# Expert pipeline in units of 512 gate and 512 up columns, with split combining and a quartered end

**Trace summary.** How to read it: one execution, slowest core, us unless ns; L and a number is a source line. 1 busy time by engine, 2 the same in 40 slices (tenths; PEclk the granted TensorE clock), 3 DMA queues, 4 the chain that set the end, 5 groups by cost and what they waited for, 6 DMA issues and landing times.

```text
span 2051.6 us, 28065 instructions
## 1 busy us (share of the span) xinstructions
PE 1958.6 (95%) x9742; PEld 1579.9 (77%) x9742; DVE 1453.2 (71%) x1440; ACT 1163.0 (57%) x1068; POOL 46.4 (2%) x46
## 2 busy tenths in 40 slices
PE   4999999999999999889999999999999999999995
PEld 2778777777888888677788787887878878788784
DVE  4353744354454546578888888888888888888884
ACT  3132433354334445457677677776767767677773
POOL 0000120000000012000000000000000000000000
PEclk8999999999999999999999999999999999999998
DMA  9652688868653442479999999999999999999992
GB/s 324 223 177 84 235 303 279 279 212 287 226 165 122 165 151 56 164 238 367 317 355 367 314 367 317 365 367 315 367 315 367 366 315 366 314 368 367 322 367 78
DMA packets 419995, 566.80 MB, mean 276 GB/s; under 512 B 33378, under 2 KB 337184, under 8 KB 419936
## 3 DMA queue, kind: packets, MB, share of 16 engines
q1 hardware_dynamic: 418720, 561.95, 80.9%
q0 software_dynamic: 1216, 4.02, 0.5%
HBM read 560.87 MB, written 5.04 MB: 276 GB/s over the span
## 4 chain that ended last, share of the span: by engine, by line
PE 88%; DVE 4%; DMA 2%; issue 2%; ACT 2%; DVEq 1%; SPq 1%; ACTq 0%
PE pg L1407 17%; PE pg L1409 17%; PE pg L1408 17%; PE py L1407 9%; PE py L1409 8%; PE py L1408 8%; PE turn_mix L1395 2%; PE py L1759 2%; PE turn_mix L1702 2%; PE py L1788 2%; DMA raw_gu<-in_we_up_dram 1%; PE turn_mix L1495 1%; DVE lo_gu L850 1%; PE turn_mix L1402 1%; PE py L1715 1%
## 5 line engine op out<-in xcount | busy, mean ns | idle before, releaser
L850 DVE TENSOR_TENSOR lo_gu<-raw_gu,hi_gu 128x2048 fp32r<-128x2048 f32 x330 | 754.6, 2291 | 288.9 <-ACT hi_gu L517 284.2
L517 ACT ACTIVATE hi_gu<-raw_gu 128x2048 fp32r<-128x2048 f32 x330 | 629.2, 1911 | 141.4 <-DMA raw_gu<-in_w_ff_up_dram 71.2
L1407 PE MATMUL pg<-hi_gu,a_hi 128*128 128x512 f32 x1368 | 551.6, 403 | 7.1 <-DVE a_lo L900 2.9
L1409 PE MATMUL pg<-lo_gu,a_hi 128*128 128x512 f32 x1368 | 535.8, 392 | 0.0
L1408 PE MATMUL pg<-hi_gu,a_lo 128*128 128x512 f32 x1368 | 534.3, 391 | 0.0
L858 DVE TENSOR_TENSOR lo_d<-raw_d,hi_d 128x2048 fp32r<-128x2048 f32 x148 | 339.7, 2295 | 27.9 <-ACT hi_d L532 25.6
L532 ACT ACTIVATE hi_d<-raw_d 128x2048 fp32r<-128x2048 f32 x148 | 283.2, 1914 | 73.3 <-PE py L1409 72.9
L1407 PEld LDWEIGHTS pg<-hi_gu,a_hi 128*128 128x128 f32 x1368 | 257.4, 188 | 71.1 <-issue 19.3
L1409 PEld LDWEIGHTS pg<-lo_gu,a_hi 128*128 128x128 f32 x1368 | 257.1, 188 | 55.4
L1408 PEld LDWEIGHTS pg<-hi_gu,a_lo 128*128 128x128 f32 x1368 | 257.9, 189 | 51.2 <-issue 1.9
L1407 PE MATMUL py<-hi_d,hT 128*128 128x512 f32 x680 | 270.0, 397 | 14.4 <-DVE hT L964 14.4
(11 more groups left out here) (248 smaller groups left out, 1739.7 us busy)
## 6 DMA issues: line engine op xcount, KB each, us to landing
raw_gu<-in_we_gate_dram SPq DMA_DIRECT2D x252, 512.0 KB, 7.6
raw_gu<-in_we_up_dram SPq DMA_DIRECT2D x252, 512.0 KB, 8.7
raw_d<-in_we_down_dram SPq DMA_DIRECT2D x126, 1024.0 KB, 6.8
raw_gu<-in_w_mod_dram SPq DMA_DIRECT2D x96, 512.0 KB, 5.7
raw_gu<-in_w_ff_gate_dram SPq DMA_DIRECT2D x44, 512.0 KB, 7.5
raw_gu<-in_w_ff_up_dram SPq DMA_DIRECT2D x44, 512.0 KB, 8.6
raw_d<-in_w_ff_down_dram SPq DMA_DIRECT2D x22, 1024.0 KB, 10.2
raw_gu<-in_w_qkv_dram SPq DMA_DIRECT2D x40, 512.0 KB, 4.8
```

What stands on the lines that cost most here:

```text
L517: act.activation(dst[:, 4 * h:4 * h + 4, :], raw_gu[:, u.raw_slot, 4 * h:4 * h + 4, :], ACT.Copy).then_inc(gu_hi, 1)
L850: dve.tensor_tensor(lo_[:, k, :], raw_gu[:, u.raw_slot, k, :], hi_[:, k, :].bitcast(F32), ALU.subtract).then_inc(gu_lo, 1)
L1407: pe.matmul(dst, a[0], b[0], start=first, stop=False)
L1409: return pe.matmul(dst, a[0], b[1], start=False, stop=last)
```

**Old kernel.**

| what | value |
|---|---|
| time, median of 3 runs | 2055.7 us (2052.89 to 2056.26) |
| the profiled execution's own time | 2053.41 us |
| its span | 2051.6 us |
| TensorE busy | 1958.6 us, 95% |
| VectorE busy | 1453.2 us, 71% |
| ScalarE busy | 1163.0 us, 57% |
| mean DMA rate | 276 GB/s |
| share of the chain that ended last on TensorE | 88% |
| mean granted TensorE clock | 0.989 |

**Computes.**

```python
# 16 heads of 64; softmax over the local window and all context keys together
p = softmax(concat([s_loc, s_ctx]));  y = p_loc @ v_win + p_ctx @ vc          # neighbourhood attention
h_lat = h_lat + m_lat[:, 2] * (y @ w_out_na)
f = modulate(rmsnorm(h_lat, g_ffn), m_lat[:, 3], m_lat[:, 4])
comb = one_hot(top_2(f @ w_router)) * softmax(top_2 values)                     # 2 of 8 experts
out = sum_e comb[:, e] * ((silu(f @ we_gate[e]) * (f @ we_up[e])) @ we_down[e]) # 1024 -> 3584 -> 1024
return rmsnorm(h_lat + m_lat[:, 5] * out, g_final)
```

**Change tried.** A unit of the experts now holds 512 columns of gate or of up, not 256 of each, so a row of a load is 2 KB instead of 1 KB. Two units make a pair: gate goes to one PSUM bank, up to the other, and the hidden tile is 512 wide. The down products of a pair run one pair later, across the border of two jobs; the queue loads in that order, and the rest of a job (its result, combination, the next picks, gather and modulation) is spread over fixed pairs of the next. The one-hot columns no longer carry the gates; they are float32r, the result is split into high and low part, and VectorE multiplies by the gate as it accumulates. In attention the probabilities are transposed as they are; products of the broadcast reciprocals with the identity give a second row tile, by which VectorE multiplies the outputs. In the last job the old sum is scaled and added to the residual early, and the last result runs in halves of columns and four quarters up to the squares of the final norm. The router weights move to a shared buffer and are loaded later.

```diff
+            ge = we_gate[0].rearrange("e (k p) (j c) -> e j p k c", p=P, c=UC)
+            ue = we_up[0].rearrange("e (k p) (j c) -> e j p k c", p=P, c=UC)
             de = we_down[0].rearrange("e (j f p) n -> e j p f n", p=P, f=2)
-            def load_expert(j, e):
-                load_step(gu1(0, j), d1(j, 0), ge[e, 0], ue[e, 0], de[e, 0])
-                with sp.Fori(0, (STEPSE - 1) // 2) as i:
-                    for k in (1, 2):
-                        load_step(gu1(k, j, i), d1(j, k, i), ge[e, i * 2 + k], ue[e, i * 2 + k], de[e, i * 2 + k])
-                k = STEPSE - 1
-                load_step(gu1(k, j), d1(j, k), ge[e, k], ue[e, k], de[e, k])
-            with sp.Fori(0, NE) as j:
-                load_expert(j, j)
+            def load_down(u, src):
+                sp.wait_ge(d_lo, u.before + C)
+                sp.dma_start(raw_d[:, u.slot, :, :], src).then_inc(d_land[u.slot], 16)
+            def load_main(j, e):
+                with sp.Fori(0, PAIRS - 1) as i:
+                    for k in (2, 3):
+                        load_cols(gu1(k, j, i), (ge, ue)[k % 2][e, i + 1])
+                        load_down(d1(j, k - 2, i), de[e, i * 2 + (k - 2)])
+            def load_cross(j, e_next, e_cur):
+                for k in range(2):
+                    load_cols(gu1(STEPSE + k, j), (ge, ue)[k][e_next, 0])
+                    load_down(d1(j, STEPSE - 2 + k), de[e_cur, STEPSE - 2 + k])
+            for k in range(2):
+                load_cols(gu1(k, 0), (ge, ue)[k][0, 0])
...
             def weights(u):
                 n = 2 * (u % 2)
                 dve.wait_ge(t_e, C + 2 * u + 2)
-                dve.reciprocal(rinv[:, n:n + 2], total[:, n:n + 2])
-                dve.drain()
-                for h in range(2):
-                    ins = dve.tensor_scalar(diag[:, u % 2, h, :], ident[:, :], rinv[:, n + h:n + h + 1], None, ALU.mult)
-                ins.then_inc(t_dg, 1)
+                dve.reciprocal(rinv[:, 2 * (u % 4):2 * (u % 4) + 2], total[:, n:n + 2]).then_inc(t_ri, 1)
...
+            def outs_rows(i):
+                dve.wait_ge(t_pv, C + 2 * i + 2)
+                bank = py[:, 2 + i % 2, :]
+                dve.tensor_copy(o_sb[:, i % 2, :], bank[:, T:2 * T])
+                dve.drain()
+                dve.tensor_tensor(o_sb[:, i % 2, :], bank[:, 0:T], o_sb[:, i % 2, :], ALU.mult).then_inc(o_row, 1)
...
             def accumulate(j, tt):
                 dve.wait_ge(j_comb, j * 2 + (C + tt + 1))
-                dve.tensor_tensor(acc[:, tt, :], acc[:, tt, :], py[:, 0:2, :].rearrange("p a n -> p (a n)"), ALU.add).then_inc(j_acc, 1)
...
+            def multiplied(j, s):
+                dve.wait_ge(f_sil, j * PAIRS + (C + FF0 + s + 1))
+                dve.wait_ge(gu_used, gu1(2 * s + 1, j).n + (C + 1))
+                dve.tensor_tensor(hid, pg[:, 1, :], hid, ALU.mult).then_inc(f_h, 1)
+            def pair(j, s, first, last):
+                if s or not first:
+                    lo(gu1(2 * s + 1, j))
+                if s == 1 and not first:
+                    dve.wait_ge(j_yhi, j + C)
+                    dve.tensor_tensor(y_lo, py[:, 2:4, :].rearrange("p a n -> p (a n)"), y_hi.bitcast(F32),
+                                      ALU.subtract).then_inc(j_ylo, 1)
+                if s or not first:
+                    turned_lo(j, s - 1)
+                    lo_down(d1(j, 2 * s - 1))
+                if s in (2, 3) and not first:
+                    accumulate(j - 1, s - 2)
+                if s == 4:
+                    gates_back(j)
+                    if not last:
+                        picks(j + 1)
+                if s == 4 and last:
+                    dve.drain()
+                    dve.tensor_tensor(acc[:, :, :], acc[:, :, :], mrow[:, None, :].to_broadcast([P, TT, D]), ALU.mult)
+                    dve.drain()
+                if s == 5:
+                    if last:
+                        dve.tensor_tensor(h_all[:, 1, :, :], h_all[:, 1, :, :], acc[:, :, :], ALU.add)
+                    else:
+                        modulated(j + 1)
+                if s < PAIRS - 1 or not last:
+                    lo(gu1(2 * s + 2, j))
+                if s < PAIRS - 1:
+                    if s or not first:
+                        lo_down(d1(j, 2 * s))
+                    multiplied(j, s)
+                else:
+                    multiplied(j, s)
+                    if not last:
+                        gathered_lo(j + 1)
+                    lo_down(d1(j, 2 * s))
+            def job(j, first=False, last=False):
+                for s in range(PAIRS):
+                    pair(j, s, first, last)
...
+            turned_lo(final, PAIRS - 1)
+            lo_down(d1(final, STEPSE - 1))
+            for nh in range(2):
+                cols_ = slice(nh * 512, nh * 512 + 512)
+                dve.wait_ge(l_y, C + nh + 1)
+                dve.tensor_tensor(yrow[:, cols_], py[:, 2 + nh, :], mrow[:, cols_], ALU.mult).then_inc(l_row, 1)
+                dve.wait_ge(j_yhi, final + (C + nh + 1))
+                dve.tensor_tensor(y_lo[:, cols_], yrow[:, cols_], y_hi[:, cols_].bitcast(F32), ALU.subtract).then_inc(j_ylo, 1)
+            for n in range(4):
+                nh, tt = n // 2, n % 2
+                cols_ = slice(nh * 512, nh * 512 + 512)
+                dve.wait_ge(l_comb, C + n + 1)
+                dve.scalar_tensor_tensor(out=h_all[:, 1, tt, cols_], in0=(py[:, 0, :], py[:, 1, :], pg[:, 0, :], pg[:, 1, :])[n],
+                                         scalar=jobs[:, 4 + tt, bass.ds(final, 1)], in1=h_all[:, 1, tt, cols_],
+                                         op0=ALU.mult, op1=ALU.add).then_inc(l_res, 1)
...
-                pe.wait_ge(t_dg, C + u + 1)
                 for h in range(2):
+                    pe.wait_ge(t_e, C + 2 * u + h + 1)
                     if u:
                         pe.wait_ge(*((t_ptA, C + u), (t_ptB, C + u))[h])
                     for kt in range(4):
-                        mm = pe.matmul((ptr, pm)[h][:, kt * P:kt * P + P], prob[u % 2][:, h, kt * P:kt * P + P], diag[:, u % 2, h, :],
-                                       start=True, stop=True)
+                        mm = pe.transpose((ptr, pm)[h][:, kt * P:kt * P + P], prob[u % 2][:, h, kt * P:kt * P + P], ident[:, :])
...
+                pe.wait_ge(t_ri, C + u + 1)
+                for h in range(2):
+                    d, n = slice(HD * h, HD * h + HD), 2 * (u % 4) + h
+                    pe.matmul(py[d, 2 + i % 2, T + (u % 2) * P:T + (u % 2) * P + P], rinv[:, n:n + 1].to_broadcast([P, HD]), ident[:, :],
+                              start=True, stop=True)
...
+            def up(j, k, part):
+                u = gu1(k, j)
+                pe.wait_ge(gu_lo, u.n * 2 + (C + part + 1))
+                if k == 0:
+                    pe.wait_ge(j_lo, j * 2 + (C + part + 1))
                 if part == 0:
-                    pe.wait_ge(f_h, q0 + (C - 1))
-                u = gu1(0, j)
-                pe.wait_ge(gu_lo, u.n * 2 + (C + part + 1))
-                pe.wait_ge(j_lo, j * 2 + (C + part + 1))
-                mm = products(u, 0, part)
+                    pe.wait_ge((f_sil, f_h)[k % 2], j * PAIRS + (C + FF0 + k // 2))
+                for kt in range(4 * part, 4 * part + 4):
+                    mm = three(pg[:, k % 2, :], (ag_hi[:, kt, :], ag_lo[:, kt, :]), wcols(u, kt, 0, UC), kt == 0, kt == KD - 1)
                 if part == 1:
                     mm.then_inc(gu_used, 1)
+            def turn_hidden(j, s):
+                pe.wait_ge(f_h, j * PAIRS + (C + FF0 + s + 1))
+                pe.wait_ge(f_lo, j * PAIRS + (C + FF0 + s))
+                for c_ in range(4):
+                    mm = pe.transpose(ptr[:, c_ * P:c_ * P + P], hid[:, c_ * P:c_ * P + P], ident[:, :])
+                mm.then_inc(f_tr, 1)
+            def down(j, k, nh):
+                u = d1(j, k)
+                for f in range(2):
+                    c_ = 2 * (k % 2) + f
+                    mm = three(py[:, 2 + nh, :], (hE_hi[:, c_ * P:c_ * P + P], hE_lo[:, c_ * P:c_ * P + P]),
+                               (hi_d[:, u.slot, f, nh * 512:nh * 512 + 512], lo_d[:, u.slot, f, nh * 512:nh * 512 + 512]),
+                               k == 0 and f == 0, k % STEPSE == STEPSE - 1 and f == 1)
+                return mm
+            def down_ready(j, k):
+                pe.wait_ge(f_lo, j * PAIRS + (C + FF0 + k // 2 + 1))
+                pe.wait_ge(d_lo, d1(j, k).n + (C + 1))
+            def down_unit(j, k):
+                down_ready(j, k)
+                for nh in range(2):
+                    mm = down(j, k, nh)
+                mm.then_inc(d_used, 1)
...
             def combine(j, tt):
                 if tt == 0:
-                    pe.wait_ge(j_ysb, j + (C + 1))
+                    pe.wait_ge(j_ylo, j + (C + 1))
+                    pe.wait_ge(j_back, j + (C + 1))
                 else:
                     pe.wait_ge(j_acc, j * 2 + (C + 1))
                 for nh in range(2):
```

(229 more changed lines are left out.)

102 lines of the change are left out of this document (32 added, 70 removed).

**Forecast.** The prediction took TensorE to bound the expert stage, with VectorE and DMA close behind. From 2055.7 us it took 28 for the jobs, 9 for the end, 6 for attention and 2 for the first job: 2011 us, range 1996 to 2030.

**Outcome.** Faster: a run takes 2.8% less time than it did.

| what | before | after |
|---|---|---|
| time, median | 2055.24 us (4 runs) | 1997.98 us (1995.9 to 1998.69, 4 runs) |
| span of the profiled execution | 2051.6 us | 1994.1 us |
| ratio of times | | 0.9721, 95% interval 0.9704 to 0.9738 |
| TensorE, VectorE, ScalarE busy | 95%, 71%, 57% | 96%, 72%, 57% |

What follows compares the result with a forecast made beforehand.

Steps and rivals of the forecast that it cites:

- The job's term: Expert loop: split combining products and one job's pipeline running into the next take about 3.5 us off each job, 28 us over 8.
- the wrong wait for the border: Job border: stalls of 2 to 3 us where the next job's first hidden tile waits for gate columns and picks.
- rows of 2 KB add nothing: Expert weight loads: the wider rows gain nothing while TensorE sets the pace.
- Attention: Pure transposes take about half of 1.98 us, but bias loads leave little room: 0.4 us for each of 16, 6 us in all.
- The end: After the last down product, 25.8 us before: full-width steps go or move earlier and halves overlap, about 9 us off.
- Start of the first job: First expert job: its shorter start gives 2 us.
- The other side: Expert loop: full VectorE and late products make TensorE wait about 1 us in each of 63 rounds, 2065 us; slower 0.04.

**Why the prediction was right.**

The forecast was 2011 us with a range of 1996 to 2030, 45 us of gain; the kernel took 1998.0 us, 57 us less than before. Direction and mechanism held, the sum was too small by 13 us, and the time lies near the fast edge of the range.

- **Main cause.** Inside the expert loop TensorE is the limit, and the change takes 4.1 us of its work and waits out of each job (127.46 to 123.35 us from gather to gather, 33 us over 8 jobs). Afterwards TensorE is busy 980.0 of 980 us. With only the combining products put back to float32 the kernel took 2011.8 us, so the split products are 13.8 us of it, 1.7 us a job. The other 2.4 us a job are the border: 1.6 us of it is idle time of TensorE before (13.0 us in 1007) that is gone; 0.8 us was not split further. These 2.4 us are read from the two traces; no run puts the old border back.
- **The job's term was 3.5 us a job and measured 4.1.** Right in kind, slightly small; its own parts, 1.6 us for the products and 2 to 3 us of stalls, add up to 3.6 to 4.6. But it named the wrong wait for the border: in the stretch of 3.3 us in which the chain of waits runs through VectorE's gate columns and picks, TensorE did 12 products, and its wait at the end was 0.37 us. The wait that counts came later, 1.37 us for the low part of the hidden tile. The chain shows what released what, not who stood idle. TensorE's own records of the kernel before, with the idle time ahead of each in brackets:

```profile
1149.01 0.41 PE L1495 MATMUL turn_mix<-ident,hidden 128*128 128x128 f32 x2 [0.37 <-DVE hidden L955]
...
1153.56 0.50 PE L1407 MATMUL py<-hi_d,hT 128*128 128x512 f32 x1 [1.37 <-DVE hT L964]
```

- **That rows of 2 KB add nothing was right.** With rows of 1 KB in the changed kernel it took 1996.9 us, though loads landed 1.7 us later.
- **Attention was the mis-sized step: 6 us foreseen, 14.6 us measured by the traces.** With the attention of before alone put back the kernel took 2012.1 us, 14.1 us more, or about 12 us more when each is compared with the runs of the kernel before beside it. The prediction saw that the bias loads would leave little room, but took them to leave only 0.4 us for each of the 16 row tiles. In fact a buffer's release to its next release takes 13 us and serves four row tiles, 3.25 us each against 4.07 before. The two row tiles of a pair follow each other quickly once the bias is there: their scores start on VectorE 2.4 us apart (792.66 and 795.02 us).
- **The end: 9 us foreseen.** From the last down product on it is 11.0 us shorter, but ahead of it TensorE now waits 5 us for the last down weights' conversion, and 12 products at half clock follow; the kernel before waited 0.9 us there and kept its clock. With the end whole again the kernel took 2003.1 us, still with a wait of 2.8 us and eight slow products, so the quartered end is worth 5.1 us net. This loss was not foreseen.
- **Start of the first job: 2 us foreseen.** TensorE idled 4.8 us in job 0 before and none after; no run isolates it.
- **The other side,** VectorE too full so that each round waits, did not come: VectorE is busy 883 of 980 us, and TensorE waits for it nowhere in the loop. Its price was also added up wrongly: 63 waits of 1 us on top of 2011 us make 2074, not 2065. TensorE does wait for VectorE where it has nothing else to do: with the last pair of a job finished before the next begins, the kernel took 2083.7 us, with 8.1 us of waiting a border.

By experiment, products 13.8, attention 14.1 and end 5.1 make 33 of 57 us (30 when each run is compared with the kernel before beside it). The border is 2.4 times 8, 19 us, from the traces; some 5 us stay with the first and last job and were not split.

**What to carry to other kernels.**

Where an engine is busy through the whole loop, price a change by that engine's own work per round, and test it by putting one part back: the old combining products alone cost 1.7 us a job and 13.8 us in all. Let the tail of one block run under the first products of the next, and look at the last block by itself: there nothing runs above it, so a conversion that was hidden turns into a wait and a lower clock behind it. Before a stall is read from the chain of waits, look at the limiting engine's own idle time there. When a stage sits near two limits, time the second one by a buffer's release to its next release and divide by what that serves, before saying how much is left.

**What the runs showed of the hardware.**

After a wait of 5 us TensorE's granted clock was 0.51 over the next 5.5 us and 12 products of 512 columns took 0.43 us each, the lower of its two levels (1.2 GHz); then it was 1.00 and 0.23 us again. With the end whole, a wait of 2.8 us was followed by eight products of 0.43 us or more (granted clock 0.53). In the kernel before, a wait of 1.37 us at a job border left the clock at 1.00 (1153.5 to 1158 us).

Loads from memory in rows of 2 KB reached 395 GB/s in slices of 24.5 us, rows of 1 KB 368 GB/s, at the same bytes and number of transfers. The Trainium skill, page "DMA: Bandwidth & Descriptors", section "Where 436 GB/s comes from", puts the limit of one core's loads from HBM at about 358 GB/s; this case, with one core running, measured more with either row, and the measurement decides.
